# A three-layer forward pass in one kernel: split inputs shifted by another number of bytes in each stage, and three pairs of split weights placed at unequal remainders modulo 512

**Profile.** One profiled execution on the slowest core, in us unless ns is written; L12 is line 12 of the kernel. 1 busy time (PEld: TensorE's weight loads), 2 busy tenths in 40 slices (PEclk: granted clock), 3 DMA queues, 4 the chain that ended last, 5 costly groups with the idle time before them and its releaser, 6 DMA issues.

```text
span 1764.0 us, 24804 instructions
## 1 busy us (share of the span) xinstructions
PE 1738.5 (99%) x9330; PEld 1471.1 (83%) x9330; DVE 1362.8 (77%) x1284; ACT 1126.3 (64%) x1135; POOL 134.1 (8%) x103
## 2 busy tenths in 40 slices
PE   9999999999999999999999999999999999999998
PEld 7898888899778888888888888888888878888886
DVE  3776555655689888898898888988988888965565
ACT  4654445455477777777777777777777774545443
POOL 0000000000131000000000000000000104600000
PEclk9999999999999999999999999999999999999999
DMA  9744665563499999999999999999999985446550
GB/s 296 258 162 152 214 198 182 167 191 121 133 336 391 386 382 391 355 396 386 360 394 368 379 393 362 384 392 356 394 381 365 396 297 192 143 146 200 190 188 27
DMA packets 260212, 502.86 MB, mean 285 GB/s; under 512 B 15084, under 2 KB 101669, under 8 KB 259774
## 3 DMA queue, kind: packets, MB, share of 16 engines
q1 hardware_dynamic: 252160, 474.67, 75.3%
q0 software_dynamic: 7072, 26.69, 4.8%
q10 hardware_dynamic: 926, 0.76, 0.1%
HBM read 494.18 MB, written 12.65 MB: 287 GB/s over the span
## 4 chain that ended last, share of the span: by engine, by line
PE 89%; DVE 6%; DMA 2%; ACT 1%; issue 1%; POOL 1%; SPq 0%; POOLq 0%; DVEq 0%; ACTq 0%
PE psum L638 23%; PE psum L641 23%; PE psum L640 23%; PE psum L944 8%; PE psum L946 4%; DVE psum L2558 2%; PE psum L1284 1%; DMA ring<-in_w_in 1%; PE psum L829 1%; DVE wl L1933 1%; PE psum L797 1%; ACT wh L1432 1%; PE psum L780 1%; PE psum L768 1%; PE psum L769 1%
## 5 line engine op out<-in xcount | busy, mean ns | idle before, releaser
L1933 DVE TENSOR_TENSOR wl<-ring,wh 128x2048 fp32r<-128x2048 f32 x441 | 1009.2, 2291 | 175.8 <-ACT wh L1432 174.3
L1432 ACT ACTIVATE wh<-ring 128x2048 fp32r<-128x2048 f32 x450 | 862.4, 1917 | 213.4 <-PE psum L638 164.8
L638 PE MATMUL psum<-wh,xT 128*128 128x512 f32 (+1 forms) x1104 | 420.6, 381 | 1.5 <-DVE wl L1933 1.3
L641 PE MATMUL psum<-wh,xT 128*128 128x512 f32 (+1 forms) x1104 | 413.7, 375 | 0.0
L640 PE MATMUL psum<-wl,xT 128*128 128x512 f32 (+1 forms) x1104 | 413.5, 375 | 0.0
L638 PE MATMUL psum<-wh,wnh 128*128 128x512 f32 x672 | 265.5, 395 | 0.1
L640 PE MATMUL psum<-wl,wnh 128*128 128x512 f32 x672 | 262.5, 391 | 0.0
L641 PE MATMUL psum<-wh,wnl 128*128 128x512 f32 x672 | 262.5, 391 | 0.0
L638 PEld LDWEIGHTS psum<-wh,xT 128*128 128x128 f32 x1104 | 207.8, 188 | 40.6 <-issue 2.9
L641 PEld LDWEIGHTS psum<-wh,xT 128*128 128x128 f32 x1104 | 207.8, 188 | 38.6
L640 PEld LDWEIGHTS psum<-wl,xT 128*128 128x128 f32 x1104 | 208.1, 188 | 35.8
(11 more groups left out here) (361 smaller groups left out, 1478.2 us busy)
## 6 DMA issues: line engine op xcount, KB each, us to landing
ring<-in_w_moe SPq DMA_DIRECT2D x336, 1024.0 KB, 6.6
ring<-in_w_dense SPq DMA_DIRECT2D x33, 1024.0 KB, 5.4
ring<-in_w_in_ab SPq DMA_DIRECT2D x14, 1024.0 KB, 11.2
ring<-in_w_in_cd SPq DMA_DIRECT2D x12, 1024.0 KB, 5.4
ring<-in_w_gate SPq DMA_DIRECT2D x11, 1024.0 KB, 5.4
ring<-in_w_up SPq DMA_DIRECT2D x11, 1024.0 KB, 5.6
ring<-in_w_down SPq DMA_DIRECT2D x11, 1024.0 KB, 4.9
ring<-in_w_in SPq DMA_DIRECT2D x6, 1024.0 KB, 8.1
```

Source lines behind the costliest of these rows:

```text
L638: last = pe.matmul(o, a[0], b_[0], start=first, stop=False)
L641: return pe.matmul(o, a[1], b_[0], start=False, stop=final)
L1432: act.activation(upper_half[i], ring[:, u_, :], ACT.Copy).then_inc(hi_ready[s_], 1)
L1933: dve.tensor_tensor(lower_half[i], ring[:, u_, :], upper_half[i].bitcast(F32), ALU.subtract)\
```

**Timings so far.**

| | before |
|---|---|
| time, median of 3 runs | 1768.07 us (1766.98 to 1768.53) |
| span of the profiled execution | 1764.0 us |
| TensorE matmul, busy | 1738.5 us (99%), 9330 instructions |
| TensorE weight load, busy | 1471.1 us (83%) |
| VectorE, busy | 1362.8 us (77%) |
| ScalarE, busy | 1126.3 us (64%) |
| DMA, mean | 285 GB/s, 502.86 MB |
| granted TensorE clock | nine tenths or more in each of the 40 slices |
| chain of waits, TensorE's share | 89% |

**Task.**

```python
def _swiglu(x, w1, w3, w2):
    return (jax.nn.silu(x @ w1) * (x @ w3)) @ w2

def _moe(x, w_router, w1, w3, w2):
    logits = (x @ w_router).astype(jnp.float32)
    top_v, top_i = lax.top_k(logits, TOP_K)
...
    for e in range(N_EXPERTS):
        y = y + _swiglu(x, w1[e], w3[e], w2[e]) * combine[..., e:e + 1]
    return y

def first_block(...):
    for layer in range(DEPTH):                 # two layers
        mix = _mixer_ab(...) if layer % 2 == 0 else _mixer_cd(...)
        x = _layernorm(ALPHA * x + mix, ln_g[layer, 0], ln_b[layer, 0])
        ffn = _swiglu(...) if layer % 2 == 0 else _moe(...)
        x = _layernorm(ALPHA * x + ffn, ln_g[layer, 1], ln_b[layer, 1])
    return x

def second_block(x, ...):                      # the third layer
    proj = rms_norm(h, mix_norm_g[l]) @ w_in[l]
...
    h = h + mixed @ w_out[l]
    u = rms_norm(h, ffn_norm_g[l])
    h = h + (jax.nn.silu(u @ w_gate[l]) * (u @ w_up[l])) @ w_down[l]
    return rms_norm(h, final_norm_g)
```

**Change tried.** All tiles keep their sizes but for the buffer of the split tokens, which grows by 48 elements; the order in which they are placed changes. Each of six stages (mixer and feed-forward block of the first, the second and the third layer) puts the tokens' two halves at an offset of its own, `SHIFTS`: 0, 0, 192, 0, 64 and 64 bytes. By the sizes of the tiles ahead of them the pairs of weight halves then begin at remainders 128 and 128, 128 and 256, 320 and 192; the tokens at 128, in the second layer's mixer at 320 and in the third layer at 192; `wnh` and `wnl` stay at 128 and 384. `spin`, the operand of matmuls that only keep TensorE busy, now shares space with the third pair's upper half, and after the ninth step `ident_r` is used in its place. Every use of `xTh`, `xTl` and `xT_both` becomes `xt.h`, `xt.l` and `xt.both`.

```diff
+        inputs = sb("xT", [P, 2 * KT * T + 48], F32R)
+        third_at = nc.sbuf_base
+        pr = sb("pr", [P, 2, 512])
+        spin = nc.alloc_sbuf_tensor_at("spin", [P, P], F32R, offset=nc.sbuf_base)
+        pT = sb("pT", [P, 2, 512])
+        wh3 = nc.alloc_sbuf_tensor_at("wh3", [P, UW], F32R, offset=third_at)
+        places = sb("places", [P, 48])
+        wi = sb("wi", [P, TT, 8])
+        ngc = sb("ngc", [P, 2, 8])
         ring = sb("ring", [P, UNITS, UW])
         x = sb("x", [P, TT, D])
         u = sb("u", [P, TT, D])
-        wh = sb("wh", [P, 2, UW], F32R)
-        wl = sb("wl", [P, 2, UW], F32R)
-        xT_both = sb("xT", [P, 2, KT, T], F32R)
-        xTh, xTl = xT_both[:, 0], xT_both[:, 1]
+        wh0 = sb("wh0", [P, UW], F32R)
+        wl0 = sb("wl0", [P, UW], F32R)
+        wh1 = sb("wh1", [P, UW], F32R)
         wnh = sb("wnh", [P, KT * NARROW], F32R)
         wnl = sb("wnl", [P, KT * NARROW], F32R)
+        rel = sb("rel", [33, 2, H])
+        third_low_at = nc.sbuf_base
+        tq = sb("tq", [P, 4, T])
+        nr = sb("nr", [P, TT, 512])
+        wl3 = nc.alloc_sbuf_tensor_at("wl3", [P, UW], F32R, offset=third_low_at)
+        topi = sb("topi", [P, 16], U32)
+        wl1 = sb("wl1", [P, UW], F32R)
+        entry = sb("entry", [P, 4, 3], I32)
+        fold = sb("fold", [16, 8])
+        rstd_t = sb("rstd", [P, 8])
...
-        upper_half = [wh[:, 0, :], wh[:, 1, :], wh3[:, :]]
-        lower_half = [wl[:, 0, :], wl[:, 1, :], wl3[:, :]]
+        upper_half = [wh0[:, :], wh1[:, :], wh3[:, :]]
+        lower_half = [wl0[:, :], wl1[:, :], wl3[:, :]]
...
+        SHIFTS = (0, 0, 48, 0, 16, 16)
+
+        class Inputs:
+
+            def __init__(self):
+                self.stage = -1
+
+            def next(self):
+                self.stage += 1
+                a = SHIFTS[self.stage]
+                self.both = inputs[:, a:a + 2 * KT * T].rearrange("p (h k t) -> p h k t", h=2, k=KT)
+                self.h, self.l = self.both[:, 0], self.both[:, 1]
...
             def keep_busy(n, b):
 
                 for _ in range(n):
-                    pe.matmul(bank[b].rearrange("p (a j) -> p a j", a=4), spin[:, :], spin[:, :].unsqueeze(1).broadcast_to([P, 4, P]),
+                    w = ident_r if steps[0] > 8 else spin
+                    pe.matmul(bank[b].rearrange("p (a j) -> p a j", a=4), w[:, :], w[:, :].unsqueeze(1).broadcast_to([P, 4, P]),
                               start=True, stop=True)
 
...
-                        last = thirds(ps[:, c * T:(c + 1) * T], (h_[:, k, n], l_[:, k, n]), (xTh[:, k, :], xTl[:, k, :]),
+                        last = thirds(ps[:, c * T:(c + 1) * T], (h_[:, k, n], l_[:, k, n]), (xt.h[:, k, :], xt.l[:, k, :]),
                                       k == 0, k == KT - 1)
...
             def transposes(src, n=None, ks=range(KT), spins=(0, 0, 0)):
 
+                xt.next()
...
                         for k in range(4 * kh, 4 * kh + 4):
-                            pe.matmul(o, xTh[:, k, m], h_[:, k, :], start=t == 0 and k == 0, stop=False)
-                            pe.matmul(o, xTl[:, k, m], h_[:, k, :], start=False, stop=False)
+                            pe.matmul(o, xt.h[:, k, m], h_[:, k, :], start=t == 0 and k == 0, stop=False)
+                            pe.matmul(o, xt.l[:, k, m], h_[:, k, :], start=False, stop=False)
...
-                            first_of(pe.matmul(ps.rearrange("p (a t) -> p a t", a=2), h_[:, k, m], xT_both[:, :, k, :],
+                            first_of(pe.matmul(ps.rearrange("p (a t) -> p a t", a=2), h_[:, k, m], xt.both[:, :, k, :],
                                                start=k == 0, stop=False))
-                            last = pe.matmul(ps[:, 0:T], l_[:, k, m], xTh[:, k, :], start=False, stop=k == KT - 1)
+                            last = pe.matmul(ps[:, 0:T], l_[:, k, m], xt.h[:, k, :], start=False, stop=k == KT - 1)
                         last.then_inc((up_done if w else one_done)[s], 1)
...
                     k = 4 * j + kk
-                    last = thirds(bank[w][:, :], (h_[:, kk, :], l_[:, kk, :]), (xTh[:, k, 0:P], xTl[:, k, 0:P]),
+                    last = thirds(bank[w][:, :], (h_[:, kk, :], l_[:, kk, :]), (xt.h[:, k, 0:P], xt.l[:, k, 0:P]),
...
             def copy_piece(t, kh):
+                if (t, kh) == (0, 0):
+                    xt.next()
                 trs[0] += 1
                 act.wait_ge(tr_done, trs[0])
                 of, k, m = piece(t, kh)
-                act.activation(xTh[:, k, m], of, ACT.Copy).then_inc(tr_evac, 1)
+                act.activation(xt.h[:, k, m], of, ACT.Copy).then_inc(tr_evac, 1)
 
...
-                dve.tensor_tensor(xTl[:, k, m], of, xTh[:, k, m].bitcast(F32), ALU.subtract).then_inc(tr_low, 1)
+                dve.tensor_tensor(xt.l[:, k, m], of, xt.h[:, k, m].bitcast(F32), ALU.subtract).then_inc(tr_low, 1)
```

More of the change, by code:

```diff
@@ L162, in build @@
         ones = sb("ones", [P, P])
-        rel = sb("rel", [33, 2, H])
         bias = sb("bias", [P, H, T])
@@ L166, in build @@
         gnorm = sb("gnorm", [P, P])
-        fold = sb("fold", [16, 8])
+        half = sb("half", [P, 8])
         cw = sb("cw", [P, 4, 32])
[L169 to L172, removed]
         tk = sb("tk", [P, 4, T])
@@ L181, in build @@
         kiT = sb("kiT", [P, T])
-        wi = sb("wi", [P, TT, 8])
         score_at = nc.sbuf_base
@@ L186, in build @@
         lg = sb("lg", [P, 2, 512])
[L187 to L190, removed]
         gnat = sb("gnat", [P, TT, T])
         gT = sb("gT", [P, 2, T])
-        ngc = sb("ngc", [P, 2, 8])
         ga_at = nc.sbuf_base
@@ L197, in build @@
         small = sb("small", [P, 256])
-        rstd_t = sb("rstd", [P, 8])
-        topi = sb("topi", [P, 16], U32)
         trip_i = sb("trip_i", [1, 1], I32)
-        half = sb("half", [P, 8])
         cur = sb("cur", [P, 4])
         row_at = sb("row_at", [P, 4], I32)
-        entry = sb("entry", [P, 4, 3], I32)
         entry_at = sb("entry_at", [P, 1], I32)
         slots = sb("slots", [P, 3], I32)
-        places = sb("places", [P, 48])
         slotg = sb("slotg", [P, 1])
-        spin = sb("spin", [P, P], F32R)
         psum = ctx.enter_context(nc.psum_tensor("psum", [P, 8, 512], F32))
@@ L597, in _ @@
             halves = Split()
+            xt = Inputs()
             steps = [0]
@@ L673, in proj_natural @@
                     for k in range(KT):
-                        last = thirds(ps[:, t * 256:(t + 1) * 256], (h_[:, k, :], l_[:, k, :]), (xTh[:, k, m], xTl[:, k, m]),
+                        last = thirds(ps[:, t * 256:(t + 1) * 256], (h_[:, k, :], l_[:, k, :]), (xt.h[:, k, m], xt.l[:, k, m]),
                                       k == 0, k == KT - 1, turned=True)
@@ L702, in narrow @@
                     if k == 0:
-                        first_of(pe.matmul(ps[0:16, 0:T], w[:, k, :], xTh[:, k, :], start=True, stop=False))
-                    pe.matmul(ps[0:8, 0:T], w[:, k, 0:8], xTl[:, k, :], start=False, stop=False)
+                        first_of(pe.matmul(ps[0:16, 0:T], w[:, k, :], xt.h[:, k, :], start=True, stop=False))
+                    pe.matmul(ps[0:8, 0:T], w[:, k, 0:8], xt.l[:, k, :], start=False, stop=False)
                     if k > 0:
-                        last = pe.matmul(ps[0:16, 0:T], w[:, k, :], xTh[:, k, :], start=False, stop=k == KT - 1)
+                        last = pe.matmul(ps[0:16, 0:T], w[:, k, :], xt.h[:, k, :], start=False, stop=k == KT - 1)
                 last.then_inc(step_done, 1)
@@ L779, in tile_pair @@
                         for k in range(KT):
-                            last = pe.matmul(bank[4 + j][:, t * 256:(t + 1) * 256], xTh[:, k, m], l_[:, k, :],
+                            last = pe.matmul(bank[4 + j][:, t * 256:(t + 1) * 256], xt.h[:, k, m], l_[:, k, :],
                                              start=False, stop=t == 1 and k == KT - 1)
@@ L899, in out_unit @@
                     m = slice(t * P, (t + 1) * P)
-                    xs = (uTh[:, k, m], uTl[:, k, m]) if k < 4 else (xTh[:, k, m], xTl[:, k, m])
+                    xs = (uTh[:, k, m], uTl[:, k, m]) if k < 4 else (xt.h[:, k, m], xt.l[:, k, m])
                     c = slice(n * 512, (n + 1) * 512)
@@ L913, in sums_of @@
                             last = thirds(bank[4 + 2 * t + n][:, :], (w[0][:, kk, c], w[1][:, kk, c]),
-                                          (xTh[:, kx, m], xTl[:, kx, m]), False, kx == KT - 1, turned=True)
+                                          (xt.h[:, kx, m], xt.l[:, kx, m]), False, kx == KT - 1, turned=True)
                         if j == 3:
@@ L957, in first_up @@
                         first_of(pe.matmul(bank[f].rearrange("p (a t) -> p a t", a=2), h_[:, k, f * P:(f + 1) * P],
-                                           xT_both[:, :, k, :], start=k == 0, stop=False))
+                                           xt.both[:, :, k, :], start=k == 0, stop=False))
                 pe.wait_ge(taken[s][u_], loads)
@@ L961, in first_up @@
```

(22 more changed lines are left out.)

**Predicted.** TensorE, busy 99% of the span, was taken to set the end, so only matmul intervals could change. From 1768.07 us before, 5 of 7 us in reach were taken off, giving 1763 us, range 1745 to 1774.

**After the run.** New time over old: 1.0033, so close to no change.

The changed kernel takes 1772.16 us (median of 7 runs, 1771.8 to 1775.04) against 1768.07 us before: ratio 1.0033, 95% interval 1.0022 to 1.0045. It is slower. The ratios here are estimates from all the runs and not the quotients of the medians: this one comes to 5.8 us, the medians lie 4.1 us apart, the two profiled spans 6.3.

The account below looks back on a forecast made before the run.

Parts of the forecast that it names:

- pair 2's extra: Matmuls with weight-half pair 2, in the experts and some 110 other units: 50 ns more a unit, 4 ns a matmul.
- 7 us are in reach: Gain if pair 2 became quick: 5.6 us over a third of 336 expert units, 1.8 over others; 5 taken.
- The other 1.8 us: Pair 2's slowness outside the experts: 50 ns a unit over a third of some 110 other units.
- The way to a slower time: Pair 1 becomes as slow as pair 2: 50 ns for another third of units, 7 us, 1775 us; slower 0.25.
- The rival that blamed the writers: Raised in the experiments: VectorE writing pair 2's lower half at 192 slows other pairs' expert matmuls; no chance given.
- wider upside: 13 ns per matmul not columns; if a collision, some 8,000 matmuls hold 100 us, of which part could go.

**Why the prediction was wrong.**

The prediction was 1763 us, with a faster kernel the likeliest; measured were 1772.16 us, inside its range of 1745 to 1774 but slower than before. The main cause of the measured loss: in the experts a matmul that streams a weight half was quickest, 227 ns from start to start, where the half and the operand stored in TensorE began at the same remainder modulo 512 bytes, 128 (or, for the stored `wnl`, 256 away), and the change moved two of the six halves to places that are no better: pair 2's had been slow and stayed so, pair 1's had been quick. Both halves of pair 1 had been at the tokens' remainder, 128, and its lower half went to 256: its units of twelve matmuls rose from 2.72 to 2.77 us. That the places of these two operands are the cause was shown from both sides. With all six halves at 128 these units took 2.72 us with each of the three pairs, the experts 947.7 us in place of 952.8 before and 961.7 after the change, and the kernel 0.9967 of the time before (0.9956 to 0.9978); with, besides, only the experts' stored tokens moved to 192, their first products took 2.80 us a unit and the down products still 2.72 to 2.73. Whether the distance of the two counts, or each one's own remainder, is not shown: nothing was run with both at another common remainder.

Point by point:

- That the change acts only through what one matmul takes from start to start, in a kernel where TensorE is busy 99% of the span, was right. Counts and waits stayed, and 9.0 us were lost inside the experts' stream of matmuls.
- That the place of a pair sets its speed, read from the slower pair 2 of the kernel before (2.77 us a unit, halves at 320 and 256), was right.
- The step that failed is "if a better place ends pair 2's extra, 7 us are in reach; I take 5". The prediction took the new place for a better one, with no row that said so. Pair 2's lower half went from 256 to 192 with the stored operands at 128 and 384, and its down unit took 2.78 us, as slow as before. Of the 7 us, 5.6 lay in the experts by the prediction's sum, and most of them were there to be had: the layout with all halves at 128 won 5.1 us there. The rows even held the hint, since the quick pairs lay where the tokens lay. The other 1.8 us were mis-sized: the mixers of the first two layers use pairs 0 and 1 alone, and in that of the third layer pair 2, before the change, was the quicker one, 2.79 us for 24 matmuls of 256 columns against 2.88 with pairs 0 and 1.
- The way to a slower time that the prediction named, pair 1 becoming as slow as pair 2 for 7 us, is what happened: 0.05 us over 112 units is 5.6 of the 9.0 us.
- What it did not have is that a unit hands its rhythm on. Pair 0 kept its remainders and lost 0.03 us a unit, 3.4 us in all. With pair 1's lower half put back alone, pair 0 was quick again, but pair 1, now at the remainders of before, took 2.75 to 2.76 us behind pair 2: its first seven matmuls were off by up to 9 ns, the last five ran at 227. The effects therefore do not add: one moved half alone cost 3.4 or 3.5 us in the experts, both together 9.0. Nor is it handed on always: in the kernel before, pair 1 ran at 227 ns from its first matmul on, right behind the slow pair 2.
- The rival that blamed the writers fell: with ScalarE's and VectorE's splits in the experts cut to an eighth, VectorE's busy time went from 1363.4 to 747.9 us, and the experts took 961.6 us in place of 961.7. The Trainium skill, page "SBUF — State Buffer", section "SBUF: two separate sides", says that TensorE and ScalarE never wait on another engine at SBUF; for TensorE this run agrees.
- Outside the experts the change won a little: 2.7 us by the two traces. In the second layer's mixer, where the shifted tokens are streamed in 256 columns past stored weights at 128, the second matmul of a block went from 119.5 to 114.7 ns. There a distance helps, so "the same remainder is quickest" holds for the experts' 512 columns and is no general rule.
- The prediction's wider upside was 13 ns per matmul that are not columns, from twice 120.0 ns at 256 columns less 226.7 at 512. The loss lay in the 256 columns. In the third layer's mixer pair 0 (its halves at 128 throughout) had the tokens move from 128 to 192, and 24 matmuls went from 2.88 to 2.72 us, 113.3 ns each; twice that is 226.7. By the same working nothing is left over at 512 columns, and the 100 us that the prediction saw in some 8,000 matmuls were not there.

The starts of 24 matmuls of pair 0 in the third layer's mixer, and of the next 24, before the change and after it:

```profile
1479.02 0.28 PE L638 MATMUL psum<-xT,wh 128*128 128x256 f32 x1
...
1481.90 0.28 PE L638 MATMUL psum<-xT,wh 128*128 128x256 f32 x1
```

```profile
1483.61 0.28 PE L654 MATMUL psum<-xT,wh 128*128 128x256 f32 x1
...
1486.33 0.28 PE L654 MATMUL psum<-xT,wh 128*128 128x256 f32 x1
```

Left open: what in the chip makes the interval depend on the two addresses, whether the period is 512 bytes (`wnl`, 256 away, was as quick), and why the same remainders can give different rhythms. With pair 1's lower half at 256 and pair 2's at 256, in two layouts that differ elsewhere, a first-product unit of pair 1 took 2.74 us in one and 2.78 in the other. And with the tokens at 192 and pair 0 at 128, 256 columns took 113 to 114 ns in the third layer's mixer of the changed kernel, but 117 to 119 with all halves at 128.

**What to carry to other kernels.**

Where TensorE is busy all the time, look at the interval of like matmuls by buffer: if one of several buffers in rotation is slower by a few nanoseconds each time, suspect its address, and look at where the quick buffers lie for the cure. Place streamed and stored operands by a measurement of the very form that fills the time, since 512 and 256 columns wanted different places here. Move one tile at a time, because a unit out of step can also slow the next, which then looks guilty without having changed.

**What the runs showed of the hardware.**

- The interval of 512-column matmuls with a full weight load behind each depends on the two operands' addresses: 227 ns at best, 233 on the mean (2.80 us over twelve) with the stored operand 64 bytes further on than the streamed half modulo 512. A weight load of 188 ns runs beside each stream. The Trainium skill, page "SBUF — State Buffer", section "Who interferes with whom", gives TensorE two independent read ports, one for the streamed operand and one for the load; the measured intervals show that where the two lie still matters.
- The pattern repeats exactly: at the same place in a unit of pair 2 the interval of the changed kernel had a standard deviation of under 1 ns over the down products of all experts, while neighbours in the unit differed by up to 10 ns (226 to 236).
- Coming from a slow unit, TensorE needed up to seven matmuls, some 1.6 us, to fall back to 227 ns: seven behind pair 2 with its lower half at 192, three behind first products with the tokens at 192, none behind pair 2 in the kernel before.
- At their quickest 256 columns took half as long as 512: 113.3 ns against 226.7 (2.72 us for 24 and for 12 matmuls). Both operands at remainder 128 gave 226.7 ns at 512 columns but 120.0 at 256.
